# The last norm of a mixture-of-experts stage, divided between VectorE, ScalarE and GpSimd

## The diff under test

For the blocks 0 to 5 the norm is finished in another way. VectorE computes the reciprocal of the root as before and then only -mean x reciprocal (`nm`). ScalarE makes `Y * rs + nm` in one pass (`unit`), GpSimd multiplies by the weight row and adds the bias row (`affine`) ahead of the scatter of that block. The last block is finished on VectorE as before.

```diff
+    nm = [st.sb(f"nm{r}", [P, 1], MAIN + 139968 + r * 32) for r in range(2)]
...
+            def affine(b):
+                r = b % 2
+                pool.wait_ge(unit_done, b + 1)
+                if b == 0:
+                    pool.wait_ge(lnp_in, 16)
+                nc.gpsimd.tensor_tensor(Y[r][:, :], Y[r][:, :], LNP[:, 0:D], ALU.mult).then_inc(scaled_done, 1)
+                pool.wait_ge(scaled_done, b + 1)
+                nc.gpsimd.tensor_tensor(Y[r][:, :], Y[r][:, :], LNP[:, D:2 * D], ALU.add).then_inc(y_done, 1)
...
             def deliver(b):
                 r = b % 2
-                pool.wait_ge(y_done, b + 1)
+                if b == NBLK - 1:
+                    pool.wait_ge(last_done, 1)
+                else:
+                    pool.wait_ge(y_done, b + 1)
...
             for b in range(NBLK):
+                if b < NBLK - 1:
+                    affine(b)
                 deliver(b)
...
+            def unit(b):
+                r = b % 2
+                act.wait_ge(nm_done, b + 1)
+                nc.scalar.activation(Y[r][:, :], Y[r][:, :], ACT.Identity, scale=rs[r][:, 0:1], bias=nm[r][:, 0:1]
+                                     ).then_inc(unit_done, 1)
...
                 if x % EPG == 1 and x > EPG:
                     root(x // EPG - 1)
+                if x % EPG == 2 and x > EPG:
+                    unit(x // EPG - 1)
...
                 dve.wait_ge(rs_done, b + 1)
                 dve.wait_ge(mv_done, b + 1)
-                if b == 0:
-                    dve.wait_ge(lnp_in, 16)
+                if b < NBLK - 1:
+                    nc.vector.scalar_tensor_tensor(nm[r][:, :], mv[r][:, 0:1], -1.0, rs[r][:, :], ALU.mult, ALU.mult
+                                                   ).then_inc(nm_done, 1)
+                    return
                 nc.vector.scalar_tensor_tensor(Y[r][:, :], Y[r][:, :], mv[r][:, 0:1], LNP[:, 0:D], ALU.subtract, ALU.mult
                                                ).then_inc(gain_done, 1)
-                dve.wait_ge(gain_done, b + 1)
+                dve.wait_ge(gain_done, 1)
                 nc.vector.scalar_tensor_tensor(Y[r][:, :], Y[r][:, :], rs[r][:, :], LNP[:, D:2 * D], ALU.mult, ALU.add
-                                               ).then_inc(y_done, 1)
+                                               ).then_inc(last_done, 1)
```

More of the change, by code:

```diff
@@ L3924, in moe @@
                                 "gain_done", "y_done"))
+    nm = [st.sb(f"nm{r}", [P, 1], MAIN + 139968 + r * 32) for r in range(2)]
+    nm_done, unit_done, scaled_done, last_done = (
+        st.sem(n) for n in ("nm_done", "unit_done", "scaled_done", "last_done"))
     order = []
```

## The computation

```python
def layer_norm(x, g, b):
    xf = x.astype(jnp.float32)
    xc = xf - jnp.mean(xf, axis=-1, keepdims=True)
    var = jnp.mean(xc * xc, axis=-1, keepdims=True)
    return (xc * lax.rsqrt(var + LN_EPS) * g + b).astype(x.dtype)

def hierarchical_moe(x, ...):
...
    h = jax.nn.silu(jnp.einsum("td,edf->tef", t, expert_w_gate)) \
        * jnp.einsum("td,edf->tef", t, expert_w_up)
    h = h * combine[:, :, None].astype(h.dtype)
    y = jnp.einsum("tef,efd->td", h, expert_w_down)
...
# end of second_block:
        ffn = hierarchical_moe(h, router_group_w[l], ...)
        h = layer_norm(DEEPNORM_ALPHA * h + ffn, ln2_g[l], ln2_b[l])
```

## Where the time went without the edit

| what | value |
|---|---|
| time, median of 3 runs | 2631.08 us (2628.15 to 2633.32) |
| the profiled execution's own time | 2629.68 us |
| its span in the profile | 2627.8 us |
| TensorE busy | 2517.4 us (96%) |
| VectorE busy | 1430.6 us (54%) |
| ScalarE busy | 751.1 us (29%) |
| GpSimd busy | 1295.9 us (49%) |

### Profiler output for the unedited kernel

One profiled execution on the slowest core, in us unless ns is written; L12 is line 12 of the kernel. 1 busy time (PEld: TensorE's weight loads), 2 busy tenths in 40 slices (PEclk: granted clock), 3 DMA queues, 4 the chain that ended last, 5 costly groups with the idle time before them and its releaser, 6 DMA issues. The chain is left out here.

```text
span 2627.8 us, 37656 instructions
## 1 busy us (share of the span) xinstructions
PE 2517.4 (96%) x15148; PEld 2150.4 (82%) x15148; DVE 1430.6 (54%) x2011; ACT 751.1 (29%) x1205; POOL 1295.9 (49%) x419
## 2 busy tenths in 40 slices
PE   7999999999999999999999999999999999959997
PEld 5888888888898788877888887788988888948775
DVE  5687787367765653026111215556644063369997
ACT  5101001135211431105110104344532011138874
POOL 1455455441653057683777776663446776600000
PEclk9999999999999999999999999998999999979998
DMA  6243343224211022142223225210112322639994
GB/s 276 104 145 136 135 154 134 102 80 157 80 64 52 1 100 96 66 148 80 80 87 113 96 78 191 86 69 18 58 42 97 129 96 80 236 141 387 373 378 161
DMA packets 57031, 335.49 MB, mean 128 GB/s; under 512 B 7124, under 2 KB 8276, under 8 KB 27648
## 3 DMA queue, kind: packets, MB, share of 16 engines
q1 hardware_dynamic: 55312, 327.84, 34.0%
q0 software_dynamic: 1584, 5.78, 0.5%
HBM read 315.23 MB, written 22.07 MB: 128 GB/s over the span
## 5 line engine op out<-in xcount | busy, mean ns | idle before, releaser
L189 POOL TENSOR_TENSOR whi<-raw,one_col 128x2048 fp32r<-128x2048 f32 (+4 forms) x154 | 516.2, 3352 | 766.8 <-PE bank L209 629.7
L192 POOL TENSOR_TENSOR wlo<-raw,whi 128x2048 fp32r<-128x2048 f32 (+4 forms) x154 | 678.0, 4402 | 12.1
L364 DVE SCALAR_TENSOR_TENSOR cond_junk<-cond_ring,cond_rows 128x1024 f32<-128x1024 f32 x112 | 237.6, 2121 | 15.6 <-DMA cond_ring<-w_ada_rows_dram 7.4
L207 PE MATMUL bank<-uh_a,whi 128*128 128x512 f32 (+1 forms) x704 | 238.3, 338 | 2.9 <-POOL wlo L192 1.7
L208 PE MATMUL bank<-ul_a,whi 128*128 128x512 f32 (+1 forms) x704 | 237.8, 338 | 0.0
L209 PE MATMUL bank<-uh_a,wlo 128*128 128x512 f32 (+1 forms) x704 | 237.6, 337 | 0.0
L4139 DVE TENSOR_TENSOR moe_wl<-moe_raw,moe_wh 128x2048 fp32r<-128x2048 f32 x84 | 189.5, 2285 | 7.2 <-DMA xs_scratch<-moe_tok,moe_dest 5.4
L4075 ACT ACTIVATE moe_wh<-moe_raw 128x2048 fp32r<-128x2048 f32 x84 | 159.8, 1912 | 26.6 <-PE bank L4050 20.6
L207 PEld LDWEIGHTS bank<-uh_a,whi 128*128 128x128 f32 x704 | 134.3, 191 | 18.2 <-issue 4.0
L208 PEld LDWEIGHTS bank<-ul_a,whi 128*128 128x128 f32 x704 | 134.3, 191 | 13.8
L209 PEld LDWEIGHTS bank<-uh_a,wlo 128*128 128x128 f32 x704 | 134.1, 190 | 14.1
(11 more groups left out here) (649 smaller groups left out, 6437.9 us busy)
## 6 DMA issues: line engine op xcount, KB each, us to landing
moe_raw<-moe_w_dram SPq DMA_DIRECT2D x84, 1024.0 KB, 7.5
cond_ring<-w_ada_rows_dram SPq DMA_DIRECT2D x56, 512.0 KB, 3.5
raw<-gu_a_dram SPq DMA_DIRECT2D x22, 1024.0 KB, 5.7
raw<-gu_b_dram SPq DMA_DIRECT2D x22, 1024.0 KB, 4.8
raw<-wqkv_dram SPq DMA_DIRECT2D x12, 1024.0 KB, 4.8
raw<-dn_b_dram SPq DMA_DIRECT2D x16, 704.0 KB, 4.1
n_ada<-w_ada_dram SPq DMA_DIRECT2D x8, 1024.0 KB, 19.8
raw<-wv_dram SPq DMA_DIRECT2D x8, 1024.0 KB, 4.9
```

Source lines behind the costliest of these rows:

```text
L189: e.nc.gpsimd.tensor_tensor(e.whi[p][:, 0:f], e.raw[p][:, 0:f], e.one_col[:, 0:1].to_broadcast([P, f]), ALU.mult).then_inc(e.w_hi, 1)
L192: e.nc.gpsimd.tensor_tensor(e.wlo[p][:, 0:f], e.raw[p][:, 0:f], e.whi[p][:, 0:f].bitcast(F32), ALU.subtract).then_inc(e.w_split, 1)
L207: e.nc.tensor.matmul(out, wh, xh, start=first, stop=False)
L364: V.scalar_tensor_tensor(self.junk[:, :], w[:, :], 1.0, self.rows[:, s, :], ALU.mult, ALU.mult, accum_out=e.mods[:, n0 + u, s:s + 1]).then ...
```

## Expected

VectorE was taken to bound the expert stage, with TensorE and the DMA engines close behind. 0.2 us left of the freed time against a 1.8 us hold gave net +1.6 us in five blocks: 8 us on 2631, 2639 us, range 2628 to 2649.

## Measured

New time over old: 1.0042, so close to no change.

| kernel | median | lowest to highest | runs |
|---|---|---|---|
| before | 2627.09 us | 2624.71 to 2633.32 | 11 |
| changed | 2637.30 us | 2635.08 to 2640.55 | 11 |

The ratio of the changed kernel to the one before is 1.0042, with a 95% interval of 1.0034 to 1.0049. By the medians it is 10.2 us more, or 0.39%. The eleven runs of before include the three that were known ahead of the change (median 2631.08 us), which lay a little high; the other eight have a median of 2625.43 us.

A forecast was written before the change was run, and what follows sets the result against it.

The forecast's parts named there:

- What bounds the stage: Expert stage: VectorE is what the others wait for, busy 49.3 of 50 us; relieving it saves only about 1 us a block.
- The freed time becomes a wait: Each block's norm: VectorE waits for ScalarE's eviction of the next block's rows; of 2.4 us freed, 0.2 us is left.
- GpSimd holds VectorE: After each block's norm: VectorE's next split waits for GpSimd's second pass, 1.8 us, making net +1.6 us a block.
- The step that was mis-sized: After the norm: PSUM-reading operations fill VectorE's time to 2424.0, then the split waits for the second pass until about 2425.8.
- Five blocks: Net +1.6 us counts in five of six blocks; the sixth comes when hardly any split is left.
- The other side: GpSimd's passes hold nothing and ScalarE's wait is short: up to 1 us kept a block, 2625 us; chance of faster 0.12.

## Review

### Why the prediction came true, and which term was too small

The forecast was 8 us more than the median known then, 2639 us, with a range of 2628 to 2649 us; measured were 10.2 us more and 2637.3 us. That the absolute time came closer than the sum is luck: the three runs of before that were known then lay 4 us above the median of eleven.

**What bounds the stage.** The prediction said that VectorE bounds it, with about 1 us to be saved in a block of 35 us before TensorE and the DMA engines take over. The bound was right. A block took 36.25 us, and the room was somewhat larger: with VectorE relieved and nobody waited for, it took 34.64 us, 1.6 us less, and TensorE was busy all the time in the window read.

**The freed time becomes a wait.** The prediction said that ScalarE's new pass stands in its list ahead of the eviction that VectorE needs next, so that 0.2 us of 2.4 would be left. VectorE indeed stood idle 2.28 us in each of the blocks 0 to 4, and 0.1 us was left. With GpSimd's two passes left out and this wait kept, the kernel took 2627.1 us, the time of before.

**GpSimd holds VectorE.** This is the main cause of the measured outcome. GpSimd's second pass held one split of VectorE (the operation that makes the low part of a weight tile) for 2.2 us in each of the blocks 0 to 4: a pair of splits took 6.71 us instead of 4.48. Leaving both passes out removed the loss (ratio to before 1.0001), and leaving only the second out removed it too (1.0000). With ScalarE's pass put later in its list VectorE's wait fell to 0.2 us, but both of GpSimd's passes met splits, and the ratio stayed at 1.0034. The Trainium skill, SBUF — State Buffer, sections "SBUF: two separate sides" and "Who interferes with whom", says that a VectorE instruction with two SBUF inputs and a GpSimd instruction that reads SBUF contend for a shared pair of ports, which the one that starts first keeps for its whole length while the other waits. The traces agree: the splits, with two SBUF inputs, stretched by 1.7 to 2.25 us, while operations with one input in PSUM kept their 1.29 and 0.42 us beside GpSimd's pass.

**The step that was mis-sized.** The prediction put the hold at 1.8 us, by this picture: the second pass begins while VectorE still reads PSUM, and the next split waits for what is left of it. That the two exclude each other was right; which of them came first was not. In the run the pass came 0.04 us after that split had begun. ScalarE's pass, which it follows, took 1.25 us and not 1.0, and GpSimd's first pass 2.41 us and not 2.2. So the second pass waited for the split to end, about 2.1 us, and then held the following one for 4.51 - 2.28 = 2.23 us, nearly its own length. A block cost 2.07 us net and not 1.6: 36.25 - 2.4 freed + 2.28 wait + 2.23 hold = 38.36, against 38.32 us measured. That the missed order changed the sum so little follows from this: in either order the hold is at most about one pass.

**Five blocks.** Five intervals carried 10.4 us, and from block 5's norm to the end the difference was 0.3 us, so the count of five was right. The reason given, that hardly any split is left there, was not the whole of it: one split was held there too, for 1.74 us, just after VectorE had stood idle for 4.60 us. In the kernel without GpSimd's passes that last stretch took the same 31.5 us, so this hold cost nothing.

**The other side.** The forecast named 2625 us, 6 us less than the time known then, for the case that GpSimd's passes fall between VectorE's without holding it and ScalarE's wait is short. With the passes left out and ScalarE's pass put later in its list, so that both the hold and the wait were gone, the kernel reached 2618.5 us, 8.4 us less than before. That both conditions are needed is shown: with the hold alone gone it took 2627.1 us, with all but 0.2 us of the wait gone and the hold kept 2636.0 us. A kernel that keeps GpSimd's passes and places them where they hold nothing was not tried.

### What to carry to other kernels

Work taken off a saturated engine is won only if the helper's result does not stand ahead of something that this engine needs next in the helper's own list; here 2.28 us of 2.4 freed went back in this way. And a pass moved from VectorE to GpSimd cost VectorE nearly the pass's whole length, 1.8 to 2.25 of 2.4 us, where VectorE's next operation had two SBUF inputs. Ask what VectorE runs at that moment, since the same 2.4 us pass cost nothing beside an idle VectorE or one that read PSUM. That GpSimd is idle for half of the kernel by the page tells nothing of this, and neither does VectorE's busy time, which counts the held time as work.

### What the hardware showed beyond the expected

A GpSimd pass that is issued while a split runs gets its turn right after that one split, though VectorE has the next split ready: in the changed kernel and in the two other kernels that keep passes, none of 1024 elements took over 4.54 us, which is no more than one split (2.28 us) and the pass (2.4 us). So a busy VectorE did not keep GpSimd out; each pass got its turn, and where VectorE had the next split ready it delayed it by 1.8 to 2.25 us.

GpSimd's instruction for the indirect store, which took 0.95 us before, took 2.75 us in the blocks 0 to 5 of the changed kernel. With no passes at all but ScalarE's result later, it still took 2.5 us in the blocks 0 to 4, where it began while a split ran. It took 0.95 us in the kernel before, where it began beside a PSUM-reading operation of VectorE, and with no passes and ScalarE's place as in the change, where it began while VectorE stood idle. It seems to wait for splits in the same way, but it did not stretch one: with no passes and ScalarE's result later all 84 splits took 2280 to 2293 ns. What part of it waits was not tried.
